# Decays of the keys to the end of the prefix: one backward scan per channel half in place of chunk scans, sums and subtractions

### What does this kernel compute?

```python
def _gla_chunk_step(state, inp):
    q, k, v, g = inp
    b = jnp.cumsum(g, axis=2)
    inter = jnp.einsum('bhcd,bhde->bhce', q * jnp.exp(b), state)
    ...
    b_last = b[:, :, -1, :]
    k_dec = k * jnp.exp(b_last[:, :, None, :] - b)
    state = jnp.exp(b_last)[..., None] * state + jnp.einsum('bhjd,bhje->bhde', k_dec, v)
    return state, inter + intra
...
glog = jax.nn.log_sigmoid(gk_lr @ w_gk[l] + b_gk[l]) / GLA_GATE_NORMALIZER
```

### What was edited?

The chunk scans of `gk_b` go, with the small sums (`tail`) and the subtractions from them. In their place one scan per half runs backward over the log gates of tokens 895 to 1 and writes the exponents of keys 894 to 0 straight into `kd`. Two scans over the last 128 tokens remain for the own chunk. ScalarE takes the exponentials of the two halves one by one, VectorE multiplies them with the keys one by one, and does so ahead of the levels' subtractions. The key of token 894 is copied instead of multiplied, since its decay is one. `kd` moves out of the bytes of `gk_b` into those that the shorter `bsum` leaves free.

```diff
--- before.py
+++ after.py
@@ -108,6 +108,8 @@
     _col += _n
 N_PARAMS = _col
 
+LAST_KEY = PRE * CH - HALO
+
 LEVELS = [64, 32, 16, 8, 4, 2, 1]
 NL = len(LEVELS)
 
@@ -220,7 +222,8 @@
             lru[s]["xc_lo"] = at(f"lru_xc_lo{s}", [P, S], F32R, R2 + 16 * KIB * s)
             lru[s]["ts"] = at(f"lru_ts{s}", [P, S], F32, R2 + 16 * KIB * s)
         kk = at("kk", [P, 2, S], F32, R1)
-        bsum = at("bsum", [P, 2, S], F32, R1 + 8 * KIB)
+        kd = at("kd", [P, 2, PRE, CH], F32, R1 + 8 * KIB)
+        bsum = at("bsum", [P, 2, CH], F32, R1 + 15 * KIB)
         v_tok = at("v_tok", [P, GLA_HEADS * P], F32, R1 + 16 * KIB)
         v_row = at("v_row", [1, GLA_HEADS * P], F32, R1 + 20 * KIB)
         k_row = at("k_row", [1, 2 * P], F32, R1 + 22 * KIB)
@@ -228,7 +231,6 @@
         gk_a = at("gk_a", [P, 2, S], F32, R2)
         gk_b = at("gk_b", [P, 2, S], F32, R2 + 8 * KIB)
         lev = at("lev", [P, NL, 2, CH], F32, R2)
-        kd = at("kd", [P, 2, PRE, CH], F32, R2 + 8 * KIB)
         kd_hi = at("kd_hi", [P, PRE, 2 * P], F32R, R2 + 16 * KIB)
         kd_lo = at("kd_lo", [P, PRE, 2 * P], F32R, R2 + 23 * KIB)
         state = [at(f"state{i}", [P, 2, P], F32, R2 + (30 + i) * KIB) for i in range(2)]
@@ -289,7 +291,6 @@
         small = const("small", [P, 12, LRU_TILES])
         table = const("table", [P, 1])
         sel = const("sel", [P, 2])
-        tail = const("tail", [P, 2, PRE])
         dec = const("dec", [P, 2])
         srec = const("srec", [P, NC])
         m_rstd = const("m_rstd", [P, N_MEM])
@@ -823,7 +824,7 @@
             keys(4)
 
 
-            pe.wait_ge(s_kd, 1)
+            pe.wait_ge(s_kd, 2)
             pe.wait_ge(s_mstd, 2)
             pe.wait_ge(s_ve, GLA_HEADS)
             for c in range(PRE):
@@ -1182,10 +1183,12 @@
                 act.dma_start(raw(n)[:, :], wstream[W_ROW[n], :, :]).then_inc(s_raw[RAW_OF[n][0]], 16)
 
             scale = 1.0 / GATE_NORM
-            act.wait_ge(s_ex_in, 1)
-            flat_kd = kd[:, :, :, :].rearrange("p j c i -> p j (c i)")[:, :, 0:PRE * CH - 1]
-            act.activation(flat_kd, flat_kd, ACT.Exp, scale=scale).then_inc(s_ex, 1)
-            act.activation(qe[:, :, 1:], bsum[:, :, S - CH:], ACT.Exp, scale=scale).then_inc(s_ex, 1)
+            for j in range(2):
+                act.wait_ge(s_ex_in, j + 1)
+                decays = kd[:, j, :, :].rearrange("p c i -> p (c i)")[:, 0:LAST_KEY]
+                act.activation(decays, decays, ACT.Exp, scale=scale).then_inc(s_ex, 1)
+            act.wait_ge(s_ex_in, 3)
+            act.activation(qe[:, :, 1:], bsum[:, :, :], ACT.Exp, scale=scale).then_inc(s_ex, 1)
             act.activation(dec[:, :], dec[:, :], ACT.Exp, scale=scale).then_inc(s_ex, 1)
 
             def own_value(h):
@@ -1194,7 +1197,7 @@
 
             for h in range(2):
                 own_value(h)
-            act.wait_ge(s_ex_in, 2)
+            act.wait_ge(s_ex_in, 4)
             act.activation(lev[:, :, :, :], lev[:, :, :, :], ACT.Exp, scale=scale).then_inc(s_ex, 1)
             for h in range(2, GLA_HEADS):
                 own_value(h)
@@ -1475,27 +1478,26 @@
             step.settle()
 
             dve.wait_ge(s_mh, 1)
+            decays = [kd[:, j, :, :].rearrange("p c i -> p (c i)") for j in range(2)]
+
+            for j in range(2):
+                dve.tensor_tensor_scan(decays[j][:, 0:LAST_KEY][:, ::-1], ones[:, 0:1].to_broadcast([P, LAST_KEY]),
+                                       gk_b[:, j, 1:LAST_KEY + 1][:, ::-1], 0.0, ALU.mult, ALU.add).then_inc(s_ex_in, 1)
             step(dve.tensor_copy(dec[:, :], gk_b[:, :, PRE * CH - 1]))
             for j in range(2):
-                for c in range(NC):
-                    cs = slice(c * CH, (c + 1) * CH)
-                    step(dve.tensor_tensor_scan(bsum[:, j, cs], ones[:, :], gk_b[:, j, cs], 0.0, ALU.mult, ALU.add))
-            step.settle()
-            dve.wait_ge(s_sevac, len(SMALL))
-
-            chunk_sums = bsum[:, :, :].rearrange("p j (c i) -> p j c i", i=CH)
-            step(dve.tensor_copy(tail[:, :, PRE - 1], chunk_sums[:, :, PRE - 1, CH - HALO]))
-            for c in reversed(range(PRE - 1)):
-                step.settle()
-                step(dve.tensor_tensor(tail[:, :, c], chunk_sums[:, :, c, CH - 1], tail[:, :, c + 1], ALU.add))
-            step.settle()
-
-            for j in range(2):
-                ins = dve.tensor_tensor(kd[:, j, :, :], tail[:, j, :].unsqueeze(2).to_broadcast([P, PRE, CH]),
-                                        chunk_sums[:, j, 0:PRE, :], ALU.subtract)
+                ins = dve.tensor_tensor_scan(bsum[:, j, :], ones[:, :], gk_b[:, j, S - CH:], 0.0, ALU.mult, ALU.add)
                 if j == 0:
                     step(ins)
             ins.then_inc(s_ex_in, 1)
+            step.settle()
+            dve.wait_ge(s_ex_in, 3)
+            dve.wait_ge(s_sevac, len(SMALL))
+            for j in range(2):
+                step(dve.tensor_copy(decays[j][:, LAST_KEY:LAST_KEY + 1], kk[:, j, LAST_KEY:LAST_KEY + 1]))
+                step(dve.memset(decays[j][:, LAST_KEY + 1:], 0.0))
+                dve.wait_ge(s_ex, j + 1)
+                dve.tensor_tensor(decays[j][:, 0:LAST_KEY], decays[j][:, 0:LAST_KEY], kk[:, j, 0:LAST_KEY],
+                                  ALU.mult).then_inc(s_kd, 1)
             dve.wait_ge(s_mrec, 2)
 
             def key(i):
@@ -1504,7 +1506,7 @@
                 dve.tensor_tensor(xk[:, i, :], ps[:, (i + 2) % 4, 0:N_MEM], m_rstd[:, :], ALU.mult).then_inc(s_xke, 1)
 
 
-            own_b, own_k, own_q = bsum[:, :, S - CH:], kk[:, :, S - CH:], qq[:, :, HALO:]
+            own_b, own_k, own_q = bsum[:, :, :], kk[:, :, S - CH:], qq[:, :, HALO:]
             for L, m in enumerate(LEVELS):
                 sv, bv = (t.rearrange("p j (n h m) -> p j n h m", h=2, m=m) for t in (lev[:, L, :, :], own_b))
                 for j in range(2):
@@ -1517,18 +1519,13 @@
             dve.tensor_tensor(qk[:, :, :], own_q, own_k, ALU.mult).then_inc(s_qk, 1)
             key(0)
 
-            dve.wait_ge(s_ex, 1)
-            flat_kd = kd[:, :, :, :].rearrange("p j c i -> p j (c i)")
-            step(dve.memset(flat_kd[:, :, PRE * CH - 1:], 0.0))
-            dve.tensor_tensor(flat_kd[:, :, 0:PRE * CH - 1], flat_kd[:, :, 0:PRE * CH - 1],
-                              kk[:, :, 0:PRE * CH - 1], ALU.mult).then_inc(s_kd, 1)
-            dve.wait_ge(s_ex, 3)
+            dve.wait_ge(s_ex, 4)
 
             step(dve.tensor_copy(qe[:, :, 0:1], qq[:, :, HALO - 1:HALO]))
             dve.tensor_tensor(qe[:, :, 1:], qe[:, :, 1:], own_q, ALU.mult).then_inc(s_qe, 1)
             for i in range(1, 4):
                 key(i)
-            dve.wait_ge(s_ex, 4)
+            dve.wait_ge(s_ex, 5)
             for L, m in enumerate(LEVELS):
                 sv, kv, qv = (t.rearrange("p j (n h m) -> p j n h m", h=2, m=m)
                               for t in (lev[:, L, :, :], own_k, own_q))
```

### Where does the old version spend its time?

How to read it: one execution, slowest core, us unless ns; L and a number is a source line. 1 busy time by engine, 2 the same in 40 slices (tenths; PEclk the granted TensorE clock), 3 DMA queues, 4 the chain that set the end, 5 groups by cost and what they waited for, 6 DMA issues and landing times.

```text
span 474.0 us, 6336 instructions; the slowest of 8 cores (459.2 to 474.0 us)
## 1 busy us (share of the span) xinstructions
PE 412.9 (87%) x2424; PEld 357.6 (75%) x2424; DVE 302.0 (64%) x451; ACT 162.4 (34%) x282; POOL 268.7 (57%) x173
## 2 busy tenths in 40 slices
PE   5999996399989809999999999999969969698964
PEld 4689885167658809999897987999957959587953
DVE  1986994999988998223243014224785867767884
ACT  3772024717294013322131204143233233324224
POOL 3996699461993931870019557803942837463660
PEclk9999999689979957999999988888876868779978
DMA  7974331006123730101799995067863957849001
GB/s 171 333 244 138 122 134 50 39 2 220 32 101 99 257 134 0 46 1 36 233 290 328 349 338 203 1 212 248 294 248 109 288 201 228 299 146 327 22 1 44
DMA packets 23069, 77.86 MB, mean 164 GB/s; under 512 B 3680, under 2 KB 4096, under 8 KB 22912
## 3 DMA queue, kind: packets, MB, share of 16 engines
q1 hardware_dynamic: 22176, 74.59, 47.6%
q10 hardware_dynamic: 864, 2.88, 2.0%
HBM read 76.94 MB, written 0.52 MB: 163 GB/s over the span
## 4 chain that ended last, share of the span: by engine, by line
PE 40%; DVE 35%; ACT 8%; issue 6%; POOL 5%; DMA 4%; SPq 1%; DVEq 0%; ACTq 0%; POOLq 0%
PE ps L613 11%; PE ps L811 4%; DVE f_lo L1673 4%; DVE lru_xc L1377 4%; DVE conv L1683 4%; PE ps L956 3%; PE ps L677 3%; DVE bsum L1482 3%; PE ps L1050 3%; DMA raw_gla<-wstream 3%; DVE conv L1686 3%; PE ps L621 3%; ACT w_hi L1119 2%; POOL w_lo L486 2%; ACT conv L1294 2%
## 5 line engine op out<-in xcount | busy, mean ns | idle before, releaser
L486 POOL TENSOR_TENSOR w_lo<-raw_own,w_hi 128x1024 fp32r<-128x1024 f32 x29 | 77.0, 2657 | 2.4
L481 POOL TENSOR_SCALAR w_hi<-raw_gla 128x1024 fp32r<-128x1024 f32 x20 | 24.1, 1203 | 86.1 <-DMA raw_gla<-wstream 39.8
L481 POOL TENSOR_SCALAR w_hi<-raw_own 128x1024 fp32r<-128x1024 f32 x30 | 39.6, 1319 | 52.4 <-PE ps L603 19.1
L486 POOL TENSOR_TENSOR w_lo<-raw_gla,w_hi 128x1024 fp32r<-128x1024 f32 x20 | 50.1, 2507 | 1.7
L613 PEld LDWEIGHTS ps<-ht,raw_h 128*128 128x128 f32 x208 | 29.4, 223 | 1.1 <-issue 0.4
L613 PE MATMUL ps<-ht,raw_h 128*128 128x130 f32 x208 | 29.6, 308 | 0.0
L1294 ACT ACTIVATE conv<-gate,par 128x128 f32<-128x128 f32 x22 | 10.9, 494 | 51.5 <-DVE gate L1679 51.5
L1683 DVE SCALAR_TENSOR_TENSOR conv<-gate,par,conv 128x128 f32<-128x128 f32 x22 | 18.2, 827 | 13.9 <-ACT conv L1294 13.9
L1050 PE MATMUL ps<-w_hi,ht_hi 128*128 128x512 f32 (+1 forms) x48 | 22.2, 463 | 0.0
L613 PE MATMUL ps<-h_own,raw_h 128*128 128x130 f32 x64 | 10.5, 341 | 13.4 <-ACT vT L1193 13.4
L1673 DVE TENSOR_TENSOR f_lo<-f_new,f_hi 128x128 fp32r<-128x128 f32 x22 | 20.8, 945 | 1.8 <-ACT f_hi L1304 1.8
(11 more groups left out here) (291 smaller groups left out, 1228.5 us busy)
## 6 DMA issues: line engine op xcount, KB each, us to landing
raw_own<-wstream SPq DMA_DIRECT2D x54, 512.0 KB, 6.1
raw_gla<-wstream SPq DMA_DIRECT2D x39, 512.0 KB, 7.5
raw_h<-wstream SPq DMA_DIRECT2D x28, 512.0 KB, 6.5
x<-xT SPq DMA_DIRECT2D x7, 512.0 KB, 10.8
raw_own<-xtok SPq DMA_DIRECT2D x7, 512.0 KB, 4.0
raw_h<-wstream ACTq DMA_DIRECT2D x4, 512.0 KB, 7.2
mem_raw<-memT SPq DMA_DIRECT2D x1, 1024.0 KB, 5.8
raw_own<-wstream SPq DMA_DIRECT2D x2, 384.0 KB, 8.8
```

The lines of the kernel that those rows point to most:

```text
L481: pool.tensor_scalar(w_hi[:, i % SPLIT, :], raw(n)[:, :], 1.0, 1.0, ALU.mult, ALU.mult).then_inc(s_hi["pool"], 1)
L486: pool.tensor_tensor(w_lo[:, SPLIT_AT[n] % SPLIT, :], raw(n)[:, :], w_hi[:, SPLIT_AT[n] % SPLIT, :].bitcast(F32), ALU.subtract).then_inc(s ...
```

### How fast was the old version?

| what | value |
| --- | --- |
| time, median of three runs | 468.66 us (468.55 to 469.28) |
| profiled execution's own time: span of its slowest core, core 7 | 474.0 us |
| spans of the eight cores | 459.2 to 474.0 us |
| PE, DVE, ACT, POOL busy | 87%, 64%, 34%, 57% |
| PE waited at L613 (own values) for ACT's eviction of vT, L1193 | 13.4 us, once |
| GpSimd idle, waiting for PE at L603 | 18.2 us, once |
| granted TensorE clock, 150 to 160, 160 to 170, 170 to 180, 180 to 190 us | 1.00, 0.85, 0.50, 0.79 |

### What was predicted before the run?

VectorE was taken to set the end where the change acts, with TensorE idle behind it. A 15 us gain on TensorE, less 1.5 us for contention and clock, gave 468.7 - 13.7 = 455 us, range 451 to 461 us.

### What happened to the run time?

New time over old: 0.9887, so faster.

The changed kernel took 462.67 and 464.29 us, 0.9887 of the kernel before (95% interval 0.9852 to 0.9923), some 5 us less. Two more of its runs took 470.69 and 476.26 us, with one die at a lower clock, and every ratio here leaves such runs out. A second set of runs on another occasion gave 0.9934 (0.9910 to 0.9957), 3 us less. So the change is worth 3 to 5 us; the forecast was 13.7.

What follows compares the result with a forecast made beforehand.

Steps and rivals of the forecast that it cites:

- VectorE sets the end where the change acts, and TensorE stands idle behind it: Decays of the keys: VectorE works 20.4 us from 155.2 us; TensorE, idle 13.4 us, gets its next matmuls only at 178.06 us.
- Scans, tail sums and subtractions of 20.4 us become 8 us, so 12 us of VectorE go: VectorE's key decays: two long scans at 3 us each, 2 us for two short scans and the copy, instead of 20.4 us.
- The products cost 2 us in their new place and the level subtractions what they cost before, so the first key is evicted near 169.5 us: VectorE: split products ahead of the level subtractions delay them 2 us; first key eviction 10 us earlier than 179.66 us.
- The key tile starts 15 us earlier, less 1.5 us for contention and a lower clock: TensorE's next key tile starts near 169.5 instead of 184.82 us; 1.5 us off for GpSimd contention and a lower clock later.
- The first own value is emptied near 164 us, and the value tiles run at the full clock: ScalarE empties own values when TensorE has just run dry; two value tiles take about 3.5 instead of 6.8 us.
- What lies behind moves with it: Matmuls, evictions and loads behind the key tile depend on buffers it frees and should move with it.
- The backward scan may be slow: Strongest contrary case: backward scans about 12 us each, VectorE hands over 6 us later, about 474 us; chance of slower 0.03.

### Why was the prediction wrong?

**The main cause.** The forecast gain was 13.7 us and the measured one 3 to 5 us, because the long duration of the chunk scans was not their cost: most of it was waiting for GpSimd. GpSimd splits five weight tiles in the same stretch, about 3.4 us each, and it and VectorE exclude each other instruction by instruction. The sixteen chunk scans took 16.9 us beside GpSimd and 5.3 us with those splits narrowed to 64 of 1024 columns, which leaves part of the weights unsplit. The change took the scans away, but not GpSimd's work; the waits went over to the instructions that VectorE now has in that stretch. With the splits narrowed, the kernel before took 455.5 us and the changed kernel 454.4 us, 0.966 and 0.965 of the kernel before: beside a GpSimd with so little to do the two are level. From the copy ahead of the scans to the end of the first memory key's eviction VectorE needed 27.0 us before and 25.0 us after the change (core 7), and 13.7 and 11.7 us with the splits narrowed. So the splits cost VectorE 13.3 us in both kernels, and the change saved it 2.0 us. The stage, from the last log-gate instruction to TensorE's first product of keys with x, went from 40.0 to 36.5 us.

Point by point:

- *VectorE sets the end where the change acts, and TensorE stands idle behind it.* Right. After the change TensorE still waited 10.0 us there, now for the first memory key's eviction. That wait is VectorE's work and not the order of this one instruction: with the eviction moved ahead of the level subtractions the kernel took 467.9 us, and TensorE waited 10.7 us at the transposes of the decayed keys instead.
- *Scans, tail sums and subtractions of 20.4 us become 8 us, so 12 us of VectorE go.* As a length in the kernel this came true, in part by luck. The 8 us hold a copy of two elements that the 20.4 us leave out; with its 2.25 us this stretch went from 22.5 to 10.5 us. As a cost of VectorE it failed: by itself, with the splits narrowed, the same work goes from 9.1 us (5.3 for the scans, 3.6 for what followed, 0.2 for the copy) to 5.0 us. Only 4.1 of the 12 us were VectorE's own; the other 8 us were waits, which came back behind it. The trace could have shown it: 16.9 us for sixteen scans of 128 is 1.06 us each, while a scan of 1024 took 2.29 us in the same kernel, which is 0.29 us for 128 elements.
- *The products cost 2 us in their new place and the level subtractions what they cost before, so the first key is evicted near 169.5 us.* This is the step that failed, and it holds the whole miss up to this point. In the stretch that GpSimd shares the two products took 4.8 instead of 2.0 us and the subtractions 9.0 instead of 3.8 us. Against the 12.0 us stand 4.8 us for the products and 5.2 us more for the subtractions, and 2.0 us are left. GpSimd itself ended at 174.35 instead of 169.6 us, since the long scans held it up. The eviction came at 177.9 us. With the products put back behind the subtractions, these waited instead, 11.6 us; the kernel took 463.8 us and the stage was 1.3 us shorter than in the changed kernel.
- *The key tile starts 15 us earlier, less 1.5 us for contention and a lower clock.* It started 6.3 us earlier, and by itself took 4.70 instead of 2.88 us after the idle time, at a granted clock of 0.62, which is more than the 1.5 us set aside for everything. (15.3 less 1.5 is 13.8, the 13.7 of the sum but for rounding.)
- *The first own value is emptied near 164 us, and the value tiles run at the full clock.* Right: 164.2 us, and TensorE ran dry only at 168.5 us. What it brought is small. With this reordering alone, ScalarE emptying two own values ahead of the exponentials in the kernel before, the stage was 1.1 us shorter, as TensorE then waits for the key's eviction and runs the key tile in 4.8 us at the low clock instead of in 2.9 us. The 6.77 us of the value tiles were also the longest of the eight cores; the others took 5.2 to 6.7 us.
- *What lies behind moves with it.* Right: from the first product of keys with x to the end the cores took 271 to 275 us after the change, and 271 to 274 us before it on the four cores with a mean granted clock of 0.90 and more.
- *The backward scan may be slow.* It isn't: 2.0 us for 894 elements with GpSimd's splits narrowed, in proportion to 2.29 us for a forward scan of 1024.

What stays open is the size of the gain within 3 to 5 us: two sets of runs gave 0.9887 (0.9852 to 0.9923) and 0.9934 (0.9910 to 0.9957), and the stage, 3.6 us shorter over the cores, agrees with both. How the 3.6 us divide is known only by subtraction: 1.1 us for the own values leaves 2.5 us for VectorE, whose own saving is 2.0 us.

### What carries over to other kernels?

Before an instruction's duration goes into a sum, set it beside the same kind of instruction where the other engine is idle. Where VectorE and GpSimd exclude each other, work taken from one moves the wait to its next instructions; what counts is the work of VectorE by itself plus that of GpSimd in the stretch. Moving GpSimd's splits to where VectorE has slack suggests itself, but was not tried here. And being short does not protect an instruction in such a stretch: each GpSimd instruction held up one of the level subtractions for its full length.

### What did the runs show of the hardware?

- Short VectorE instructions took the length of the GpSimd instruction beside them: level subtractions of 0.21 us took 1.08 us beside GpSimd's 1.05 and 2.38 us beside its 2.35 (changed kernel with the products behind the subtractions), and a copy of two elements took 2.28 us in the changed kernel and 0.14 us with the splits narrowed.
- It goes both ways: GpSimd's conversion of 64 columns took 0.24 us alone and 3.30 us, from 162.28 us on, while VectorE ran its level subtractions back to back (changed kernel with narrow splits, core 4). So an instruction of GpSimd does not always get in behind the VectorE instruction that is running.

```profile
150.77 0.24 POOL L485 TENSOR_SCALAR w_hi<-raw_own 128x64 fp32r<-128x64 f32 x1 [10.12 <-PE ps L626]
...
162.28 3.30 POOL L485 TENSOR_SCALAR w_hi<-raw_own 128x64 fp32r<-128x64 f32 x1 [0.88 <-PE ps L608]
```
